# Input and forget gates as 16 products with both weight halves in one stationary operand, and four waits in another order

**Trace summary.** The page is one execution under the profiler, slowest core; times in us unless marked ns, Lnnn a source line. Parts: engine busy times, 40 slices in busy tenths (PEclk is TensorE's granted clock), DMA queues, the critical chain, the costliest instruction groups (busy, mean ns, idle before and its releaser), DMA issues.

```text
span 1012.8 us, 19328 instructions
## 1 busy us (share of the span) xinstructions
PE 984.5 (97%) x7784; PEld 953.8 (94%) x7784; DVE 754.2 (74%) x1431; ACT 575.5 (57%) x1077; POOL 43.5 (4%) x67
## 2 busy tenths in 40 slices
PE   6999999999999999999999999899999999999997
PEld 5999989999999999999989998899999999999997
DVE  5577889877877787775565868898779777887553
ACT  4545684656655566553345467746674665655542
POOL 0011000021000000000000200000300000000000
PEclk9998999999999999999999999999999999999999
DMA  9854547566555665555587546474765668565561
GB/s 229 200 150 110 131 121 188 134 170 188 154 163 156 214 197 175 174 156 177 152 200 166 151 131 128 123 194 118 207 182 167 167 167 249 174 183 174 165 188 64
DMA packets 318962, 167.92 MB, mean 166 GB/s; under 512 B 25598, under 2 KB 317806, under 8 KB 318810
## 3 DMA queue, kind: packets, MB, share of 16 engines
q1 hardware_dynamic: 318730, 165.88, 60.0%
q10 hardware_dynamic: 144, 0.81, 0.3%
HBM read 160.12 MB, written 9.71 MB: 168 GB/s over the span
## 4 chain that ended last, share of the span: by engine, by line
PE 80%; DVE 8%; ACT 5%; DMA 4%; issue 2%; SPq 0%; DVEq 0%
PE ps_tile L973 17%; PE ps_tile L974 16%; PE ps_tile L975 16%; PE work L973 7%; PE work L975 7%; PE work L974 7%; DVE w_lo L1950 3%; DMA w_raw<-in_w_in 2%; ACT w_hi L1412 1%; ACT scores L1568 1%; DMA w_raw<-in_w_out 1%; PE work L1221 1%; DVE uc L2094 1%; PE work L1208 1%; DVE prod L2041 1%
## 5 line engine op out<-in xcount | busy, mean ns | idle before, releaser
L1950 DVE TENSOR_TENSOR w_lo<-w_raw,w_hi 128x1024 fp32r<-128x1024 f32 (+1 forms) x288 | 343.5, 1197 | 92.5 <-ACT w_hi L1412 91.9
L1412 ACT ACTIVATE w_hi<-w_raw 128x1024 fp32r<-128x1024 f32 (+1 forms) x288 | 296.0, 1029 | 146.3 <-DMA w_raw<-in_w_ffn_down 64.4
L973 PE MATMUL ps_tile<-h_hi,w_hi 128*128 128x280 f32 (+2 forms) x944 | 282.1, 299 | 0.0
L974 PE MATMUL ps_tile<-h_lo,w_hi 128*128 128x280 f32 (+2 forms) x944 | 276.0, 292 | 0.0
L975 PE MATMUL ps_tile<-h_hi,w_lo 128*128 128x280 f32 (+2 forms) x944 | 275.8, 292 | 0.0
L973 PEld LDWEIGHTS ps_tile<-h_hi,w_hi 128*128 128x128 f32 (+1 forms) x944 | 179.1, 190 | 3.4 <-issue 1.7
L974 PEld LDWEIGHTS ps_tile<-h_lo,w_hi 128*128 128x128 f32 (+1 forms) x944 | 178.7, 189 | 1.1
L975 PEld LDWEIGHTS ps_tile<-h_hi,w_lo 128*128 128x128 f32 (+1 forms) x944 | 178.3, 189 | 0.6
L973 PE MATMUL ps_tile<-xg_hi,w_hi 128*128 128x280 f32 (+2 forms) x368 | 106.5, 290 | 1.6 <-DVE x L2047 1.6
L2094 DVE SCALAR_TENSOR_TENSOR uc<-u_pad,vec,uc 128x272 f32<-128x272 f32 x240 | 107.4, 505 | 0.1
L975 PE MATMUL ps_tile<-xg_hi,w_lo 128*128 128x280 f32 (+2 forms) x368 | 106.0, 288 | 0.0
(11 more groups left out here) (396 smaller groups left out, 1788.3 us busy)
## 6 DMA issues: line engine op xcount, KB each, us to landing
w_raw<-in_w_in SPq DMA_DIRECT2D x98, 512.0 KB, 4.0
w_raw<-in_w_ffn_gate SPq DMA_DIRECT2D x44, 512.0 KB, 3.9
w_raw<-in_w_ffn_up SPq DMA_DIRECT2D x44, 512.0 KB, 3.9
w_raw<-in_w_ffn_down SPq DMA_DIRECT2D x32, 512.0 KB, 4.2
w_raw<-in_w_out SPq DMA_DIRECT2D x16, 512.0 KB, 4.2
w_raw<-in_w_ffn_down SPq DMA_DIRECT2D x14, 384.0 KB, 3.6
w_raw<-in_w_in SPq DMA_DIRECT2D x20, 256.0 KB, 3.3
c_head<-in_state_mlstm_c SPq DMA_DIRECT2D x8, 512.0 KB, 5.7
```

The source lines that it names most:

```text
L973: mm(out, hi[:, k, :], a_hi[:, k0 + k, f:T], start=first, stop=False, skip_group_check=True)
L974: mm(out, hi[:, k, :], a_lo[:, k0 + k, f:T], start=False, stop=False, skip_group_check=True)
L1412: go(h, r, ACT.Copy).then_inc(w_hi_ready, 1)
L1950: tt(lo, r, h.bitcast(F32), ALU.subtract).then_inc(w_split[n % SLOTS], 1)
```

**Starting point.**

| what | value |
|---|---|
| time, median of 3 | 1016.79 us (1012.83 to 1016.8) |
| the profiled execution: time, span | 1014.54 us, 1012.8 us |
| TensorE matmul busy | 984.5 us (97%), 7784 instructions |
| VectorE busy | 754.2 us (74%) |
| ScalarE busy | 575.5 us (57%) |
| granted TensorE clock, mean | 0.991 |
| chain that ended last | PE 80%, VectorE 8%, ScalarE 5%, DMA 4% |

**Computes.**

```python
h = rmsnorm(x, w['norm1_g'])
(q_m, k_m, v_m, i_pre, f_pre, o_pre, glu_a, glu_b, q_a, k_a, v_a, g_pre) = split_cols(h @ w['w_in'])
ig = (i_pre + w['b_igate']).astype(f32)
lf = jax.nn.log_sigmoid((f_pre + w['b_fgate']).astype(f32))
...
x = x + (g_a * y_a + g_b * y_b + g_c * y_c) @ w['w_out']
h2 = rmsnorm(x, w['norm2_g'])
gc, ffn_new = causal_dwconv(h2 @ w['w_ffn_gate'], ffn_buf, w['w_ffn_conv'], w['b_ffn_conv'])
x = x + (jax.nn.silu(gc) * (h2 @ w['w_ffn_up'])) @ w['w_ffn_down']
```

**Modification.** For the `if` piece, w_hi goes to columns 0 to 7 and w_lo to columns 32 to 39 of a stationary operand of 40 columns. One matmul with h_hi and one with h_lo per k give both halves' products; the columns between hold leftovers, and their rows are not read. VectorE adds the bias to rows 0 to 7 and then adds rows 32 to 39. The w_lo*h_lo products, which were left out before, are in the sum now.

Four orders change too: at `yb` 1 to 3 the tiles are taken ahead of the splits; ScalarE's `block_att_hi` stands ahead of `scale_unit`; VectorE's `softmax_unit_2` stands ahead of the splits; the convolution of the sample history is in two parts, the first at n = 7, the second first thing at n = 10.

```diff
+IF_LO, IF_COLS = 32, 40
...
-    return [] if n - 1 in GROUPS or n >= STEP["ya", 0] else [n + AHEAD]
+    return [] if n - 1 in GROUPS or n >= STEP["yb", 1] else [n + AHEAD]
...
-    return n >= STEP["ya", 0] and n not in GROUPS[:2] and n - 1 not in GROUPS[:2] and n < N_PIECES - AHEAD
+    return n >= STEP["yb", 1] and n not in GROUPS[:2] and n - 1 not in GROUPS[:2] and n < N_PIECES - AHEAD
...
+                            if kind == "if":
+                                both = w_hi[n % SLOTS][:, 0:KD * IF_COLS].rearrange("p (k c) -> p k c", k=KD)
+                                gate_products(bank[0:IF_COLS, 0:T], both)
...
+                def gate_products(out, both):
+
+                    for k in range(KD):
+                        mm(out, both[:, k, :], h_hi[:, k, :], start=(k == 0), stop=False, skip_group_check=True)
+                        m = mm(out, both[:, k, :], h_lo[:, k, :], start=False, stop=(k == KD - 1), skip_group_check=True)
+                    m.then_inc(runs_done, 1)
...
+            if PIECES[n][0] == "if":
+                both = w_hi[n % SLOTS][:, 0:KD * IF_COLS].rearrange("p (k c) -> p k c", k=KD)
+                return w_raw[n % SLOTS][:, s].rearrange("p (k c) -> p k c", k=KD), both[:, :, 0:8], both[:, :, IF_LO:IF_COLS]
...
+                    if n in BLOCK_AT:
+                        block_att_hi(BLOCK_AT.index(n))
                     if n - 2 in SCORES_AT[:TAIL]:
                         scale_unit(SCORES_AT.index(n - 2))
...
-                    if n in BLOCK_AT:
-                        block_att_hi(BLOCK_AT.index(n))
...
-                        o = ts(if_rows[:, :], bank[0:8, 0:T], bias_if, None, ALU.add)
+                        ts(if_rows[:, :], bank[0:8, 0:T], bias_if, None, ALU.add).then_inc(hist_sum, 1)
+                        dve.wait_ge(hist_sum, value("hist_sum", l, 6))
+                        o = tt(if_rows[:, :], bank[IF_LO:IF_COLS, 0:T], if_rows[:, :], ALU.add)
...
+                    if n - 2 in SCORES_AT[:TAIL]:
+                        softmax_unit_2(SCORES_AT.index(n - 2))
+                    if n == 10:
+                        conv_sample_2()
                     for i in splits_first(n):
                         split_lo(i, l)
...
-                    if n == 10:
-                        conv_sample()
+                    if n == 7:
+                        conv_sample_1()
...
-                    if n - 2 in SCORES_AT[:TAIL]:
-                        softmax_unit_2(SCORES_AT.index(n - 2))
```

More of the change, by code:

```diff
@@ L582, in program @@
         tap_done = sem("tap_done", KC * CONV_W)
-        hist_sum = sem("hist_sum", 5)
+        hist_sum = sem("hist_sum", 6)
         rope_sin = sem("rope_sin", 5)
@@ L935, in project @@
                                     pe.wait_ge(took_dve, value("took_dve", l, DVE_NO[old] + 1))
-                            cols = slice(0, 8) if kind == "if" else slice(j * P, (j + 1) * P)
-                            out = bank[0:8, 0:T] if kind == "if" else bank[:, first_token(l, kind):T]
-                            if len(pieces) == 1:
+                            cols = slice(j * P, (j + 1) * P)
+                            out = bank[:, first_token(l, kind):T]
+                            if kind == "if":
+                                both = w_hi[n % SLOTS][:, 0:KD * IF_COLS].rearrange("p (k c) -> p k c", k=KD)
+                                gate_products(bank[0:IF_COLS, 0:T], both)
+                            elif len(pieces) == 1:
                                 products(n, out, hi[:, :, cols], lo[:, :, cols], range(nk), opens, closes, j == 0)
@@ L2094, in taps, with conv_sample_1, conv_sample_2 @@
                             stt(dst, src, w, dst, ALU.mult, ALU.add).then_inc(tap_done, 1)
-                def conv_sample():
+                def conv_sample_1():
                     flat = u_hist[:, :, :, :].rearrange("p b t c -> p b (t c)")
+                    dve.wait_ge(hist_ready, value("hist_ready", l, 2))
+                    tt(flat, flat, vcol("w_dconv", 0, 120).unsqueeze(1).to_broadcast([P, NS, 120]), ALU.mult).then_inc(hist_sum, 1)
+                    dve.wait_ge(hist_sum, value("hist_sum", l, 1))
+                    for c in range(KC):
+                        o = nc.vector.tensor_reduce(uc[:, c, NP:T], u_hist[:, :, :, c], AX.X, ALU.add)
+                    o.then_inc(hist_sum, 1)
+                def conv_sample_2():
                     dst = uc[:, :, NP:T]
                     dve.wait_ge(hist_ready, value("hist_ready", l, 3))
-                    tt(flat, flat, vcol("w_dconv", 0, 120).unsqueeze(1).to_broadcast([P, NS, 120]), ALU.mult).then_inc(hist_sum, 1)
                     tt(u_new[:, :, :], u_new[:, :, :], vcol("w_dconv", 120, 4).unsqueeze(2).to_broadcast([P, KC, NS]), ALU.mult)\
                         .then_inc(hist_sum, 1)
[L2104 to L2108, removed]
                     dve.wait_ge(hist_sum, value("hist_sum", l, 3))
```

**Outcome.** Change in run time: -0.76%.

The changed kernel takes 1007.15 us (median of 6, 1005.36 to 1009.49), beside 1013.96 us for six runs of the kernel before (1012.83 to 1016.8). The ratio is 0.9924, with a 95% interval from 0.9906 to 0.9943: 0.76% faster. The profiled execution took 1005.36 us, with a span of 1003.6 us, 9.2 us under the span before.

A forecast was written before the change was run, and what follows sets the result against it. The prediction took TensorE, busy 97% of the span, as the bound: 2.1 us from gate products plus 5.5 us from reordering make 7.6 us off 1016.79 us, giving 1009.2 us, range 1005 to 1014 us.

The forecast's parts named there:

- The attention waits: TensorE's two waits for the low part of the attention values, 4.1 us in all; nearly all expected back by ScalarE's reordering.
- Sixteen products fewer: Gate products of the if piece: eight fewer in each of two layers, at 0.129 us each, remove 2.1 us.
- The second addition on VectorE: In the gates' stage: about half a microsecond, done well before the gate rows are used, so it costs nothing.
- The earlier convolution: History convolution three pieces earlier leaves VectorE free sooner for the rotation: perhaps 0.7 of TensorE's 1.0 us wait for rotated keys.
- At yb: Conv branch product: a weight subtraction no longer stands ahead of taking the tile, giving back most of 2.2 us.
- The way to the other side: Later splits and moved convolution delay weights at three or four pieces per layer, ending at 1018 us; over 0.5% slower: 0.03.
- splits that might take some back: VectorE's and ScalarE's weight splits could take back some of the reordering's 6.5 us, so 5.5 us was counted.

**Why the prediction was right in its time, and where its terms were wrong.**

The forecast was 1009.2 us, 7.6 us less than before; measured were 1007.15 us and a ratio of 0.9924. **The main cause of the gain is that TensorE no longer waits for the low part of the attention values. In the trace the stretches that the change touches are 7.6 us shorter, and 4.6 of that lie in the attention (1.5 us in layer 0, 3.1 in layer 1); a kernel with nothing changed but the high part, which ScalarE makes ahead of the scaling, had 4.2 us of them and a ratio of 0.994. About 2.2 us lie in the stretch of the gates and of the rotation of queries and keys. Whether any of this is left at the end hangs on the earlier convolution: without it the changed kernel is slower than the kernel before, by 0.4%. The gates' new form adds nothing that the times can tell: the four orders with the old 24 products had a ratio of 0.9905 (0.9868 to 0.9941).**

The rotation is work of three engines. TensorE makes rotated products of the queries and keys; these release GpSimd, which multiplies the queries and keys by the cosines; VectorE then adds the rest, and TensorE waits for the keys. VectorE comes to its part from other work, above all four steps ("taps") of the convolution.

- *The attention waits, 4.1 us, nearly all to come back.* Right, and for the reason given. The forecast named one of two orders that do it. With the high part moved alone, 0.2 us of the wait is left; with only VectorE's reciprocal ahead of the weight split, 0.8 us. They do not add up: each breaks the same chain.
- *Sixteen products fewer at 0.129 us, 2.1 us off the time.* The size of a product was right: the 16 of a layer run at 0.128 us. The forecast read it off the wrong rows, those of the piece that follows the gates, as their 128 stationary columns tell; the gates' own rows (8 columns) run from 69.30 to 72.00 us at the same pace. The step that failed is that what TensorE stops doing comes off the end. With the new gates alone the kernel took 1018.94 us, a ratio of 1.0036. TensorE comes to the rotation 1.0 us earlier, its products there release GpSimd earlier, and GpSimd and VectorE then collide: four VectorE taps that take 1.73 us in layer 1 of the kernel before took 3.86. TensorE waited 2.8 and 2.5 us for the rotated keys, and ran for some microseconds after that at a granted clock of 0.50. With GpSimd held back until the taps were done, and nothing else, the waits fell to 1.9 us and the ratio to 0.9993. On top of the four orders the gates bring 1.2 us in the trace, not 2.1.
- *The second addition on VectorE costs nothing.* Not borne out, and not priced. It stands right ahead of VectorE's part of the rotation, for which TensorE then waits 0.8 us in layer 0 of the changed kernel: from the bias addition to the rotation VectorE took 0.99 us there, 0.42 before.
- *The earlier convolution, 0.7 of a wait of 1.0 us.* Too low, and the sign of the whole change hangs on it. Behind the wait itself lay the same collision, in layer 0 of the kernel before, where the taps took 3.31 us. In the changed kernel TensorE still waits 0.8 us for the keys in layer 0, as it arrives earlier; with the four orders and the old gates it does not wait. With the convolution put back whole the changed kernel took 1015.67 us, a ratio of 1.0041: 9.9 us more in the trace, 6.3 of them up to the end of the waits and 3.6 at the lower clock behind them. The early half of the convolution is 3.2 us of VectorE's work. It now stands ahead of a pause in which VectorE, in the kernel before, waited 3.87 us in layer 0 and 2.73 in layer 1 for the high part of a weight. So VectorE begins its taps ahead of GpSimd's multiplications, by 0.46 and 1.56 us in the two layers of the changed kernel; with the convolution put back GpSimd was ahead, by 1.31 and 0.16. What the earlier convolution brings to the kernel before by itself was not tried.
- *At yb, taking the tile ahead of the weight subtraction gives back most of 2.2 us.* The wait named is gone, and 0.75 us of it arrived (0.52 and 0.23 us in the two layers). The rest came back a few pieces later: the wait for the merged branches' low part grew from 0.9 to 2.5 us. It was 2.4 and 2.5 us in the other kernels with this order, and 0.7 to 0.9 in those without it. VectorE's timeline has no gap of note from 258 to 287 us of the changed kernel, so a subtraction that moved behind another step was missing further on.
- *The way to the other side, weights that come late.* It hardly happened: TensorE waited 0.5 us once for a weight split. The real danger, the collision at the rotation, was not among the rivals.

The Trainium skill, "SBUF — State Buffer", section "Who interferes with whom", says that a VectorE instruction with two SBUF inputs contends with a GpSimd instruction that reads SBUF, and that the order of issue decides who is held up. The traces agree at both ends: the taps read two SBUF tensors; behind GpSimd they took 3.86 us, and 0.92 us ahead of it 1.73 us while GpSimd's took 5.25. For a row of four such instructions the first start does not decide alone: 0.25 us ahead of GpSimd the taps still took 3.31 us.

The sum by stretches: the gates and the rotation gave 2.25 us where 2.8 had been counted, the attention 4.58 for 4.1, yb 0.75 for 1.7. Of the 8.6 us counted, the forecast took off 1.0 for splits that might take some back, and so its sum met the 7.58 us of the trace. That it met so closely is luck: what took the 1.0 us back was the rotation and the wait behind yb, not the weights.

**What to carry to other kernels.**

Work taken from the bottleneck engine comes off the end only if the engines that feed it next are ahead; look up what its earlier arrival releases, and whether that collides with work on the path. Follow a wait back along all engines of its chain before counting its remedies: two reorderings that break the same chain are worth one of them. And where the releasing engine runs without a gap, a step moved on it can move the wait and not remove it.

**What was not expected of the hardware.**

- How long VectorE's taps take depends, by a fraction of a microsecond, on when they meet GpSimd's multiplications. With GpSimd ahead by 0.15 us, four taps took 3.86 us. With VectorE ahead they took 3.31 us at a lead of 0.25 us (layer 0 of the kernel before), 2.80 at 0.46 (layer 0 of the changed kernel) and 1.73 at 0.92. GpSimd's four multiplications went the other way: 3.71 us in the first two cases, then 4.72 and 5.25. So a small lead does not protect the engine that has it.
- A wait can cost more than it lasts. With TensorE's waits of 2.5 us in layer 1, its granted clock then stood at 0.50 (1.2 GHz) for 4 us and more, and the stretch from the sample scores to the sample values, which takes 16.86 us at a mean clock of 0.90 in the kernel before, took 18.31 us at 0.81 with the gates alone and 19.67 us at 0.75 with the convolution put back. The Trainium skill, "TensorE: Matmul & The Clock Gate", section "HAM oscillation — how this bites in real kernels", describes a loop whose waits for a DMA return TensorE to its lower clock. These traces agree in part. The clock also falls in this place without a wait (0.50 from 84 to 88 us of layer 0 with the orders alone, behind the 32 small products of the sample scores), and in layer 0 a wait of 2.7 us (new gates, 24 products) left the stretch at the 18.32 us of the kernel before, where waits of 2.8 and 3.1 us made it 19.27 and 19.09. In the two runs with one attention order alone the clock stayed at 1.00 there in layer 1, and the stretch took 15.29 us. What decides it is open.
- The time of a run goes with its mean granted clock. Of 22 runs of the kernel before, the four with 0.993 or more took 1011.5 to 1012.6 us, and those with 0.990 or less took 1015.1 to 1017.9 us. Of the four runs with the orders alone, two had 0.998 and took 1002 and 1002.6 us, and two had 0.993 and took 1007.3 and 1007.6 us.
